# Other rates for weaving expert gathers into four stages of a hybrid decoder step

**Trace summary.** The page is one execution under the profiler, slowest core; times in us unless marked ns, Lnnn a source line. Parts: engine busy times, 40 slices in busy tenths (PEclk is TensorE's granted clock), DMA queues, the critical chain, the costliest instruction groups (busy, mean ns, idle before and its releaser), DMA issues. The chain is left out here.

```text
span 4651.1 us, 46856 instructions
## 1 busy us (share of the span) xinstructions
PE 3289.4 (71%) x14275; PEld 1727.9 (37%) x14275; DVE 2599.4 (56%) x6546; ACT 1946.8 (42%) x6693; POOL 1488.0 (32%) x1167
## 2 busy tenths in 40 slices
PE   4998878764997889867664677995555555555556
PEld 1777665641543335534442354661111111111111
DVE  2172532367545555386555545456767767667764
ACT  1122330136355644364443224444545555545544
POOL 2554100253322223222222112224444444444433
PEclk7999789887998999966887788997777777877769
DMA  5534144388997889876898987779999999999998
GB/s 207 216 133 148 62 141 147 116 323 333 384 351 278 311 325 378 311 265 236 326 368 318 364 326 278 253 277 378 426 412 426 426 411 420 418 409 421 421 382 338
DMA packets 311886, 1449.31 MB, mean 312 GB/s; under 512 B 41041, under 2 KB 102385, under 8 KB 163282
## 3 DMA queue, kind: packets, MB, share of 16 engines
q0 software_dynamic: 152064, 1107.36, 59.7%
q1 hardware_dynamic: 145202, 331.75, 20.4%
q10 hardware_dynamic: 14368, 7.21, 0.5%
HBM read 1378.82 MB, written 74.57 MB: 312 GB/s over the span
## 5 line engine op out<-in xcount | busy, mean ns | idle before, releaser
L2408 POOL DMA_INDIRECT uv_ring<-in_peer_uv,pick_idx x1024 | 1178.3, 1151 | 2368.9 <-PE expert_acc L2573 2001.0
L2573 PE MATMUL expert_acc<-uv_ring,diag 128*64 128x512 f32 x3968 | 1282.0, 782 | 755.1 <-ACT diag L2543 730.2
L2500 DVE SCALAR_TENSOR_TENSOR uv_ring<-uv_ring,n_pairs 128x1024 f32<-128x1024 f32 x1024 | 1243.5, 1230 | 649.5 <-DMA uv_ring<-in_peer_uv,pick_idx 566.4
L2573 PEld LDWEIGHTS expert_acc<-uv_ring,diag 128*64 128x64 f32 x3968 | 294.8, 165 | 1635.1 <-ACT diag L2543 1136.4
L2530 ACT ACTIVATE gelu_cube<-dots_now 128x2 f32<-128x2 f32 x528 | 105.9, 200 | 952.9 <-DVE uv_ring L2500 911.6
L2538 ACT ACTIVATE pick_weight<-gelu_tanh,pick_share 128x1 f32<-128x1 f32 x1056 | 350.9, 379 | 17.7
L2543 ACT ACTIVATE diag<-half_pattern,pick_weight 128x64 f32<-128x64 f32 x1024 | 300.4, 340 | 16.6
L692 PE MATMUL h_acc_q<-in_w_all_q,n_all_q 128*128 128x512 f32 x640 | 289.0, 605 | 0.0
L2533 ACT ACTIVATE gelu_tanh<-gelu_cube,dots_now 128x1 f32<-128x1 f32 x1056 | 253.2, 287 | 16.1
L2535 ACT ACTIVATE pick_share<-dots_now,pick_prob 128x1 f32<-128x1 f32 x1056 | 245.2, 279 | 0.0
L689 PE MATMUL h_acc_q<-n_all_q,in_w_all_q 128*128 128x272 f32 x896 | 219.8, 402 | 10.4 <-DMA in_w_all_q<-in_w_in 10.4
(11 more groups left out here) (440 smaller groups left out, 4835.1 us busy)
## 6 DMA issues: line engine op xcount, KB each, us to landing
in_w_p<-in_w_in SPq DMA_DIRECT2D x34, 1024.0 KB, 7.1
in_w_all_q<-in_w_in SPq DMA_DIRECT2D x17, 2048.0 KB
ada_w<-in_w_ada SPq DMA_DIRECT2D x12, 2048.0 KB, 8.2
uv_ring<-in_peer_uv,pick_idx POOLq DMA_INDIRECT x1024, 14.7
past_keys_q<-in_past_keys SPq DMA_DIRECT2D x16, 1024.0 KB, 10.4
past_rows_q<-in_past_values SPq DMA_DIRECT2D x16, 1024.0 KB, 11.8
score_pair<-scores SPq DMA_DIRECT2D x66, 128.0 KB
wq_raw_p<-in_peer_wq SPq DMA_DIRECT2D x16, 512.0 KB
```

The costliest lines, as they stand in the source:

```text
L2408: pool.indirect_dma_start(self.rows_of(part, s), None, self.x["peer_uv"][0], bass.IndirectOffsetOnAxis(ap=self.idx[:, q % 2, s, k:k + 1], ...
L2500: ins = dve.scalar_tensor_tensor(out=row, in0=row, scalar=1.0, in1=self.n2[:, tile % 2, s if tile < LAST_TILE else 0, :], op0=ALU.mult, op ...
L2573: ins = pe.matmul(self.acc[s * 64:(s + 1) * 64, c, :], self.diag[:, part % DIAGS, s, :], rows, start=first, stop=last)
```

**Old kernel.**

- time, median of 3: 4652.87 us (4652.76 to 4660.52)
- profiled execution, its own time: 4652.87 us
- its span: 4651.1 us
- busy: TensorE, VectorE, ScalarE, GpSimd: 71%, 56%, 42%, 32%
- DMA over the span: 312 GB/s, 1449 MB
- second half, merge: 2495 to 2652 us
- second half, branch: 2652 to 2750 us
- second half, out: 2750 to 2852 us
- second half, norm 2: 2852 to 2895 us
- second half, query: 2895 to 3152 us
- parts 242 to 527: 3152 to 4651 us

**Computes.**

```python
mod = silu(c) @ w_ada + b_ada                      # shifts, scales, gates
h  = (rms_norm(x, norm1_w) * (1 + sc1) + sh1) @ w_in
oa = hgrn_chunked(...)                             # gated linear recurrence, 4 heads
# 3 groups x 4 heads of dilated window attention; the sample tokens read K and V caches
outs, lses = attention per group
ob = sum(softmax(lses) * outs)                     # "merge"
ya, yb = oa @ w_branch_a, ob @ w_branch_b          # "branch"
x  = x + g1 * ((gate_a * ya + gate_b * yb) @ w_out)  # "out"
n2 = rms_norm(x, norm2_w) * (1 + sc2) + sh2

# peer(n2): 16384 experts, 8 heads, 16 picks for each token and head
q  = rms_norm((n2 @ wq).reshape(T, 8, 256))        # "query"
s1, s2 = q[..., :128] @ k1.T, q[..., 128:] @ k2.T
eidx, g = top 16 of the sums of the top 16 of s1 and of s2, softmax
act = gelu(einsum('td,thkd->thk', n2, u[eidx]))
x  = x + g2 * einsum('thk,thkd->td', g * act, v[eidx])
```

**Modification.** It sets other constants for the calls of `beside` in the merge, branch, out and query phases and for the length that the front is taken to have. No instruction is added or removed; the expert parts 24 to 241 stand at other places in the streams of the second half.

```diff
@@ merge_phase
-    COST, COST_S = 5.2, 17.0
+    COST, COST_S = 12.0, 40.0
@@ branch_phase
-    COST = 3.6 * HEADS * 2 * sum(max(0.11, k * 0.00042) for _, k in pieces)
+    COST = 2 * HEADS * 2 * sum(max(0.11, k * 0.00042) for _, k in pieces)
@@ out_phase
-    COST = DC * 3.6 * max(0.11, PART * 0.00042)
+    COST = DC * 2 * max(0.11, PART * 0.00042)
@@ query_phase
-    C_Q = (3 if span.split else 7.0) * DC * sum(max(0.11, k * 0.00046) for _, k in pieces)
-    C_S = 1.5
+    C_Q = (3 if span.split else 3.7) * DC * sum(max(0.11, k * 0.00046) for _, k in pieces)
+    C_S = 0.8
@@
 MOD_US = 250.0
 FRONT_PARTS = 242
-FRONT_US = 2003.0
+FRONT_US = 2010.0
```

**After the run.** The kernel now needs 0.77% more time.

The changed kernel takes 4684.89 us (median of 6 runs, 4674.91 to 4698.72) against 4654.43 us (median of 6, 4643.41 to 4661.77) for the kernel before: ratio 1.0077, 95% interval 1.0060 to 1.0092. It is slower by 36 us by the ratio (28 to 43 us).

A forecast was written before the change was run, and what follows sets the result against it. The prediction took merge to be bound by its DMA engines and branch, out and query by TensorE. Merge's +75 us less 41 us saved in those three gave +34 us, so 4686 us, range 4660 to 4712.

The forecast's parts named there:

- 40 MB more at 419 GB/s: Merge: 19.2 more parts, two gathers of 1.05 MB each, were to cost 96 us of DMA time.
- the pacing formula: Second token half: merge from 14.4 to 33.6 parts, branch 6.9 to 3.8, out 8.3 to 4.6, query 25.3 to 13.4.
- Merge +75 us: Merge stage: gathers costing 96 us, of which idle DMA time takes in some 20 us, lengthen it by 75 us.
- Query -26 us: Query stage: 11.9 fewer parts save 13 us of matmuls, some 6 us of weight wait and some from contention and clock.
- TensorE's time for a part: Branch, out and query: a part was put at 56.7 / 51.5 = 1.1 us of TensorE.
- The 7 us that I had added for less contention and a higher clock: Query stage: the part of the 26 us saving beyond 13 us of matmuls and some 6 us of wait.
- Branch -6 us: Branch stage: bound by TensorE, 80 of 98 us busy, it was to become 6 us shorter with fewer parts.
- Out -9 us: Out stage: bound by TensorE, 89 of 102 us busy, it was to save 9 us with fewer parts.
- The sum of +34 us: Whole kernel: merge's 75 us less 41 us from query, branch and out, so slower by 34 us.
- The strongest way to the other side: Branch, out and query save 65 us, merge grows by only 50, giving 4638 us; faster had chance 0.13.

**Why the prediction was right in direction and size, and which of its steps missed.**

**The cause.** The kernel became slower because the merge stage grew by 85.2 us while the stages that were relieved gave back 46.1 us. The change moves about 20 expert parts (two gathers of 1.05 MB, 3.6 us of VectorE and 2.0 to 2.3 us of TensorE each) into the merge stage of the second half, out of the branch, out and query stages. In merge a part costs 4.3 us (85.2 us for 20 parts), in query it gave back 3.2 us (38.9 for 12), in out 1.6 (6.3 for 4) and in branch 0.3 (0.9 for 3). With norm 2, longer by 2.4 us, that is 41.6 us from merge to query in the traces, and 36 us (28 to 43) by the ratio of the timed runs: 4684.9 us, where 4686 was forecast.

**Why merge charges so much: two limits that lie close together.** The prediction named one, the DMA engines: 40 MB more at 419 GB/s. The trace agrees: merge moved 41.4 MB more (55.4 to 96.8), ran at 424 to 427 GB/s in five of the six steps of 25 us from 2575 us on, and VectorE stood 53.4 us waiting for gathers. The Trainium skill (DMA: Bandwidth & Descriptors, Specifications) gives 435 GB/s as the ceiling of the fabric into SBUF; the 427 GB/s of this stage agree with it. The limit of about 358 GB/s for the memory side of a core in the same table did not bind here, where one core ran; the page calls it, under Measured, what each core gets when both cores of a pair stream, and no run here has two. But the runs show a second limit right behind. With the bytes of every gather halved, the same change still lengthened merge by 70.5 us, from 139.8 to 210.3, at a DMA share of 0.80, and the kernel by 28.5: VectorE had 72.3 us more to do and waited only 12.6 us for gathers. With VectorE's dot products cut to an eighth and whole gathers, merge still grew by 87.3 us and the kernel by 31.3. With a quarter of the bytes and the short dot products together it grew by 45.0 us, query gave back 42.3, and the kernel became faster, 3770.0 to 3742.9 us (two runs each); from merge on the traces show 9.6 of these 27 us, and the rest, ahead of merge, is not explained. So the change was a loss with either easing alone, and none with both. That the DMA engines stretch merge by themselves is shown by the short dot products; that the second limit is VectorE is read from its work and its waits, as no run has half the bytes and short dot products at once.

**Step by step.**

- The parts in each stage by the pacing formula (14.4 to 33.6 in merge, 25.3 to 13.4 in query): right, 28 to 68 gathers and 52 to 28.
- Merge +75 us: it was +85.2. The bytes were right and were worth 97 us; the idle DMA time that they filled was 11 us (23 to 12) and not 20. Most of what stays idle lies just behind TensorE's wait of 21.7 us for sample rows: GpSimd waits 26.5 us there for a free slot of the ring, and between 2507 and 2518 us the DMA share is only 0.15 to 0.21. And that this was the work of the bytes alone was wrong, as above; this did not show in the sum, as the DMA limit was the later of the two.
- Query -26 us: it was -38.9. The term that was mis-sized is TensorE's time for a part, put at 56.7 / 51.5 = 1.1 us. The row counts 206 records, which I took for four to a part; a part leaves eight (112 records beside 28 gathers, that is 14 parts, in the changed kernel's query). With 206 / 8 = 25.75 parts the row says 2.2 us, and 12 parts 26 us in place of 13. The trace has 28.7 us less of matmuls. The wait of TensorE for ScalarE's weights, put at 6 us saved, went altogether (11.1 us to none). The 7 us that I had added for less contention and a higher clock were not there: the granted clock was 0.91 before and 0.92 after, and the stage's own matmuls took 131.0 us in place of 126.6.
- Branch -6 us: it was -0.9. I had read it as bound by TensorE, 80 of 98 us busy. Its TensorE work did fall by 6.3 us, from 79.9 to 73.6, but TensorE's wait for the first weights of the stage grew by 6.7 us (kernel before, then changed kernel):

```profile
PE branch_acc_q L1782 <- DMA branch_w_q<-in_w_branch_b: 4.5, 1, 4.5
```

```profile
PE branch_acc_q L1782 <- DMA branch_w_q<-in_w_branch_b: 11.2, 1, 11.2
```

  The longer wait goes with the fuller merge stage ahead, whose DMA engines are full to its end. The wait is 11.2 to 11.4 us in the three kernels that have 34 parts in merge and whole rows, and 4.4 to 4.7 us in those with fewer parts there or smaller rows. Where it did not grow, three parts fewer made branch shorter: 91.6 to 87.0 us with half rows, 83.5 to 77.8 with quarter rows and short dot products. With the parts of before back in branch, and merge as in the change, it took 101.7 us, against 101.8 with the parts of the change. The waits behind the first vary by several us from kernel to kernel, too: with short dot products and whole rows the stage fell from 104.7 to 100.6 us although its first wait grew from 4.7 to 11.4.

  The rest of the stage's idle time is there in both kernels. ScalarE's queue issues the stores of the new keys and values in this stage, and a group of four issues (L1746) takes it up to 16 us, during which the gate sigmoid behind it (L1752) waits. VectorE waits for these gates 10.0 and 12.0 us, TensorE then 3.3 and 9.2 us for VectorE. In the changed kernel:

```profile
2783.47 16.18 ACTq L1746 DMA_DIRECT2D out<-qk_rows_dram  x4
2799.70 1.11 ACT L1752 ACTIVATE branch_gates_q<-branch_gates_q 128x1088 f32<-128x1088 f32 x1 [15.77 <-issue]
...
2800.36 14.96 ACTq L1746 DMA_DIRECT2D out<-h_r  x4
```

  These issues took 51 us in the kernel before and 47 us in the changed one, so they do not make the difference. Moving the stores away was not tried.
- Out -9 us: it was -6.3.
- The sum of +34 us is 41.6 us in the traces and 36 (28 to 43) by the timed runs. It came out near because its misses went both ways: merge 10 us too low, branch and out 8 us too hopeful and norm 2 (2.4 us) left out, against 13 us too little for query. That the forecast lies within 2 us of the measured time is luck; the direction is not, as merge paid 85.2 us for what gave back 46.1.
- The strongest way to the other side, merge +50 us and -65 us for the rest: the three stages gave 46 us, and merge did not stay at 50 with either easing alone. With both it was +45.0, and the three stages gave 57.

**How near it was to no loss.** The price of a part is not fixed. Taking 19 parts out of query with merge as in the change, and branch and out as before it, gave 3.7 us each, and the kernel was slower than before by 0.65% (0.46 to 0.85%), where the change itself costs 0.77% (0.60 to 0.92%). Going the other way from before, 9 parts from merge into query, merge fell by 35.8 us and query rose by 39.7 (4.4 us a part, of which TensorE's wait for weights, doubled to 22.5 us, is 1.3), and the kernel took 1.0014 times as long (0.9998 to 1.0030). By this, the placement of before is about where the two stages charge the same.

The Trainium skill (Perfetto Trace Analysis, Optimization Strategy) says that where the most-contended engine changes over time, interleaving the regimes may help. Here the interleaving was there already, and the change moved work into the stage whose contended engines are those that the moved work needs itself; the trace shows this in merge's DMA share of 0.86 before and 0.95 after against query's 0.74 and 0.57.

**What to carry to other kernels.**

When background work is moved between stages, price a unit of it in each stage by every engine that it uses, not by the one that is fullest: here it was 4.3 us in a stage near its DMA and VectorE limits, 3.2 to 4.4 us beside a busy TensorE, and 0.3 us in a stage whose first weights came later behind the fuller stage ahead of it. Look at the first loads of the next stage too, as they pay for the one before. Before dividing a row's busy time by units of work, tie its record count to a second row that counts the same units, as the gathers would have done here. A limit that is confirmed by its full share is not thereby the only one: ease it on both kernels and see whether the difference goes.

**What the runs showed of the hardware that was not expected.**

- A float32 matmul of 128x512 leaves two records in this trace (eight for the four of a part), and a part costs TensorE 2.0 to 2.2 us beside other work at a granted clock of 0.91 to 0.96 (57.5 us for 26 parts, 28.8 for 14, 14.1 for 7).
- With rows of 8 KB the gathers run at up to 427 GB/s in merge. Behind the front, where next to nothing else is loaded, they moved 411 GB/s at a share of 1.00; with rows of 4 KB it was 283 at 0.82, or 345 for a full share, and with rows of 2 KB 204 at 0.71, or 287. Halving the bytes of the gathers thus took less off the DMA time than off the bytes.
- TensorE's wait for the first weights of branch was 4.4 to 4.7 us in seven kernels and 11.2 to 11.4 us in the three whose merge stage carried 34 parts with whole rows.
- Behind the front, TensorE's granted clock was 0.75 to 0.76 with whole gathers, 0.85 and 0.87 with half rows and 0.99 and 0.98 with quarter rows and short dot products, where the same matmuls stand closer together (1497, 1104 and 803 us for the same 2304 records).
- Four store issues of keys or values on ScalarE's queue took 3.3 us at the start of branch and 15 to 16 us later in it in the changed kernel; in the kernel before one of them took 17.8 us by itself.
